# Lower halves of all dense weights on VectorE, RMSNorm scale and shift on ScalarE, and a re-dealt conditioning stream in a two-layer decoder trunk

### Which function is being tuned?

```python
for i in range(DEPTH):                       # 2 layers
    mod = silu(c) @ ada_w[i] + ada_b[i]      # ada_w[i]: 1024 x 6144
    sh1, s1, g1, sh2, s2, g2 = split(mod, 6)
    h = rmsnorm(x, mix_norm_g[i]) * (1.0 + s1) + sh1
    y = chunked_sgu(h, ...) if i % 2 == 0 else retention(h, ...)
    x = x + g1 * y
    h = rmsnorm(x, ffn_norm_g[i]) * (1.0 + s2) + sh2
    y = swiglu(h, ...) if i % 2 == 0 else moe_swiglu(h, ...)   # top 2 of 8 experts
    x = x + g2 * y
return rmsnorm(x, final_norm_g)
```

### What does the change do?

GpSimd no longer splits; VectorE computes all low parts. In the norms ScalarE applies scale and shift (all of it for norms 1 and 2, the first half of each chunk for norm 3), VectorE adds the second chunk's output right after normalising the first, and the reciprocal root takes two instructions fewer. `first_block` waits for each half of the values by itself. FFN step 1 uses banks 4 and 5. Sixteen conditioning units, not twelve, are taken in the FFN, two in each of steps 2 to 9; the retention's input projection takes seven, from block 5 on, not twelve, and its output projection five, not four.

```diff
--- before.py
+++ after.py
@@ -43,7 +43,7 @@
 FFN_ORDER = sorted([(ffn_unit(k, s), k, s) for k in "ABD" for s in range(STEPS)])
-FFN_ADA = {("A", 1): 20, ("B", 1): 21, ("A", 2): 22, **{("B", s): 21 + s for s in range(2, STEPS)}}
+FFN_ADA = {(kind, s): 20 + 2 * (s - 2) + (kind == "B") for s in range(2, 10) for kind in "AB"}
 W_SGU_IN = 0
@@ -80,13 +80,11 @@
         ada(int((k, s) in FFN_ADA))
     split(2)
     for b in range(1, 12):
-        split(1)
-        ada(int(b == 1))
-        split(1)
-        ada(1)
+        split(2)
+        ada(int(b >= 5))
     for j in range(8):
         split(1)
-        ada(int(j % 2 == 0))
+        ada(int(j % 2 == 0 or j == 1))
     return out
@@ -112,9 +110,14 @@
 SPATIAL_BANKS = [(5, 6), (5, 6), (0, 1), (5, 6)]
 ROW_BLOCKS = (0, 2)
-POOL_BLOCKS = (1, 2, 3, 4, 8, 9, 10, 11)
 BLOCK_BANKS = [(0, 1), (2, 4)]
 ADA_BANK = 3
+def ffn_banks(s):
+    return (4, 5) if s == 1 else (0, 1)
 def trunk(nc, t, out):
@@ -444,17 +447,38 @@
                 nc.scalar.activation(warm[:, tables[0]:tables[0] + 1], ones[:, 0:1], ACT.Sqrt)
                 tables[0] += 1
+            def norm_value(k, c, half):
+                act.wait_ge(tr_ready, 4 * k + 2 * c + half + 1)
+                layer, second = divmod(k, 2)
+                for q in range(4):
+                    kt = 4 * half + q
+                    last = nc.scalar.activation(val_t[:, kt, P * c:P * c + P], bank[4 + 2 * c + half][:, P * q:P * q + P],
+                                                ACT.Identity, bias=mods[:, layer, 2 * second, kt:kt + 1],
+                                                scale=mulv[:, kt:kt + 1])
+                last.then_inc(val_ready, 1)
+            def norm_half(k, c, half):
+                norm_value(k, c, half)
+                act.wait_ge(val_ready, 4 * k + 2 * c + half + 1)
+                kts = slice(4 * half, 4 * half + 4)
+                nc.scalar.activation(h_hi[:, kts, P * c:P * c + P], val_t[:, kts, P * c:P * c + P], copy) \
+                    .then_inc(h_hi_ready, 1)
             def norm(k, w):
                 root_table()
                 squares(k, 0)
                 take_root(0, 1)
                 split(w)
-                norm_hi(k, 0)
-                split(w + 1)
+                norm_half(k, 0, 0)
                 squares(k, 1)
                 take_root(1, 2)
-                norm_hi(k, 1)
+                norm_half(k, 0, 1)
+                split(w + 1)
+                norm_half(k, 1, 0)
+                norm_half(k, 1, 1)
             def down_hi(i, psum, free):
@@ -512,7 +536,7 @@
                 if s >= 2:
                     act.wait_ge(t_done, a0 + (s - 1))
                 for c in range(chunks):
-                    b = c if chunks == 2 else s % 2
+                    b = ffn_banks(s)[c] if chunks == 2 else s % 2
                     nc.scalar.activation(tile[:, s % 2, c, :], bank[b][:, 0:256], ACT.Silu).then_inc(silu_done, 1)
             def ffn_hi(s, units, t0, parity, chunks):
@@ -592,8 +616,10 @@
             root_table()
             squares(3, 0)
             take_root(0, 1)
+            norm_value(3, 0, 0)
             squares(3, 1)
             take_root(1, 2)
+            norm_value(3, 1, 0)
             split(W_MOE + 1)
             split(W_MOE + 2)
@@ -695,26 +721,10 @@
                 if j < 2:
                     pool.wait_ge(v_ready, j + 1)
                     load_ln_rows(j + 2)
-            def split(w):
-                n = W_AT[w]
-                pool.wait_ge(units_dve, n)
-                pool.wait_ge(split_hi, w + 1)
-                pool.wait_ge(units_pe, w - SPLIT_RING + 1)
-                nc.gpsimd.tensor_tensor(lo[w % SPLIT_RING][:], raw[n % DENSE_RING][:],
-                                        hi[w % SPLIT_RING][:].bitcast(f32), ALU.subtract).then_inc(units_dve, 1)
             pool.wait_ge(y_blk, 4)
             pool.dma_start(trig[:, 0, 0, :], t["inv_freq"].to_broadcast([P, P])).then_inc(s_invf, 16)
-            split(W_FFN + 1)
-            split(W_FFN + 2)
-            split(W_RET_IN + 1)
-            split(W_RET_IN + 2)
-            split(W_RET_IN + 3)
             pool.wait_ge(h_ready, 12)
             pool.dma_start(decay[:], t["decay"].rearrange("p (h n) -> p h n", h=HEADS)).then_inc(s_decay, 16)
-            for b in POOL_BLOCKS[1:]:
-                split(W_RET_IN + 2 * b + 1)
             pool.wait_ge(x_ready, 6)
             nc.gpsimd.memset(yacc[:, :, :], 0.0).then_inc(yacc_zero, 1)
             nc.gpsimd.memset(pick_t[:, :, :].bitcast(f32), 0.0).then_inc(pick_t_ready, 1)
@@ -816,8 +826,14 @@
             def normalize(k, c):
                 dve.wait_ge(ss_ready, 2 * k + c + 1)
-                rsqrt(ssq[:, c:c + 1], c, c + 1, 1.0 / D_MODEL)
-                V.tensor_scalar(xn[:, c, :], x_sb[:, c, :], rstd[:, c:c + 1], None, ALU.mult).then_inc(xn_ready, 1)
+                var, r, s = rstd[:, c:c + 1], root[:, c:c + 1], step_t[:, c:c + 1]
+                V.tensor_scalar(var, ssq[:, c:c + 1], 1.0 / D_MODEL, EPS, ALU.mult, ALU.add).then_inc(var_ready, 1)
+                roots[0] += 1
+                dve.wait_ge(root_ready, roots[0])
+                link(V.reciprocal(r, r))
+                link(V.scalar_tensor_tensor(out=s, in0=r, scalar=var, in1=r, op0=ALU.mult, op1=ALU.mult))
+                link(V.tensor_scalar(s, s, -0.5, 1.5, ALU.mult, ALU.add))
+                V.tensor_scalar(xn[:, c, :], x_sb[:, c, :], r, s, ALU.mult, ALU.mult).then_inc(xn_ready, 1)
             def norm_scale(k):
@@ -827,23 +843,23 @@
                 link(V.tensor_scalar(mulv[:], mods[:, layer, 2 * second + 1, :], 1.0, None, ALU.add))
                 link(V.tensor_tensor(mulv[:], mulv[:], vecs[:, 8 * k:8 * k + 8], ALU.mult))
-            def norm_values(k, c):
+            def norm_value(k, c, half):
                 layer, second = divmod(k, 2)
-                for half in range(2):
-                    j = 2 * c + half
-                    dve.wait_ge(tr_ready, 4 * k + j + 1)
-                    for q in range(4):
-                        kt = 4 * half + q
-                        last = V.tensor_scalar(val_t[:, kt, P * c:P * c + P], bank[4 + j][:, P * q:P * q + P],
-                                               mulv[:, kt:kt + 1], mods[:, layer, 2 * second, kt:kt + 1],
-                                               ALU.mult, ALU.add)
-                    last.then_inc(val_ready, 1)
-                if k < 3:
-                    for half in range(2):
-                        dve.wait_ge(h_hi_ready, 4 * k + 2 * c + half + 1)
-                        at4 = (slice(None), slice(4 * half, 4 * half + 4), slice(P * c, P * c + P))
-                        V.tensor_tensor(h_lo[at4], val_t[at4], h_hi[at4].bitcast(f32), ALU.subtract).then_inc(h_ready, 1)
+                j = 2 * c + half
+                dve.wait_ge(tr_ready, 4 * k + j + 1)
+                for q in range(4):
+                    kt = 4 * half + q
+                    last = V.tensor_scalar(val_t[:, kt, P * c:P * c + P], bank[4 + j][:, P * q:P * q + P],
+                                           mulv[:, kt:kt + 1], mods[:, layer, 2 * second, kt:kt + 1],
+                                           ALU.mult, ALU.add)
+                last.then_inc(val_ready, 1)
+            def norm_lo(k, c, half):
+                dve.wait_ge(h_hi_ready, 4 * k + 2 * c + half + 1)
+                at4 = (slice(None), slice(4 * half, 4 * half + 4), slice(P * c, P * c + P))
+                V.tensor_tensor(h_lo[at4], val_t[at4], h_hi[at4].bitcast(f32), ALU.subtract).then_inc(h_ready, 1)
             def residual_norm(k, gate, units, w):
@@ -851,16 +867,19 @@
                 dve.wait_ge(first_chunk, k)
                 add_output(gate, 0)
                 normalize(k, 0)
-                if w is not None:
-                    norm_values(k, 0)
                 dve.wait_ge(units_pe, units)
                 add_output(gate, 1)
                 if w is None:
-                    norm_values(k, 0)
-                normalize(k, 1)
-                norm_values(k, 1)
-                if w is not None:
-                    dve.wait_ge(units_dve, W_AT[w + 1] + 1)
+                    norm_value(k, 0, 1)
+                    normalize(k, 1)
+                    norm_value(k, 1, 1)
+                else:
+                    norm_lo(k, 0, 0)
+                    normalize(k, 1)
+                    norm_lo(k, 0, 1)
+                    split(w)
+                    norm_lo(k, 1, 0)
+                    norm_lo(k, 1, 1)
             def down_lo(i, psum):
                 dve.wait_ge(at_hi, i + 1)
@@ -893,9 +912,15 @@
             split(W_SGU_IN)
             mod(3)
             norm_scale(0)
-            norm_values(0, 0)
+            for half in range(2):
+                norm_value(0, 0, half)
+            for half in range(2):
+                norm_lo(0, 0, half)
             split(W_SGU_IN + 1)
-            norm_values(0, 1)
+            for half in range(2):
+                norm_value(0, 1, half)
```

(59 more changed lines are left out.)

### Where does the old version spend its time?

One profiled execution on the slowest core, in us unless ns is written; L12 is line 12 of the kernel. 1 busy time (PEld: TensorE's weight loads), 2 busy tenths in 40 slices (PEclk: granted clock), 3 DMA queues, 4 the chain that ended last, 5 costly groups with the idle time before them and its releaser, 6 DMA issues.

```text
span 1508.7 us, 18952 instructions
## 1 busy us (share of the span) xinstructions
PE 1396.2 (93%) x6295; PEld 1134.9 (75%) x6295; DVE 1265.3 (84%) x1483; ACT 833.9 (55%) x752; POOL 96.7 (6%) x46
## 2 busy tenths in 40 slices
PE   4898977999978999978999999999999999999994
PEld 1687756888857777767888888888888888888883
DVE  6999777666779946877989999899898988989985
ACT  1452333334333335444767777677776777776762
POOL 0026020000023122000000000000000000000000
PEclk8899988999989999978999999999999999999997
DMA  9998656677636765854999999999999999999941
GB/s 319 355 352 251 224 168 223 210 242 246 228 123 221 262 227 181 281 193 150 362 344 344 370 336 350 355 336 370 340 348 366 329 360 350 342 369 332 352 178 43
DMA packets 296307, 427.36 MB, mean 283 GB/s; under 512 B 16528, under 2 KB 220312, under 8 KB 296256
## 3 DMA queue, kind: packets, MB, share of 16 engines
q1 hardware_dynamic: 295440, 424.04, 82.7%
q0 software_dynamic: 816, 2.69, 0.7%
HBM read 425.64 MB, written 1.05 MB: 283 GB/s over the span
## 4 chain that ended last, share of the span: by engine, by line
PE 78%; DVE 13%; issue 3%; ACT 3%; SPq 1%; DMA 1%; DVEq 0%; ACTq 0%
PE bank L1266 16%; PE bank L1268 16%; PE bank L1267 16%; PE bank L1284 7%; PE bank L1286 7%; PE bank L1285 7%; DVE acc L778 3%; PE bank L1549 2%; DVE lo L755 2%; PE bank L1443 1%; DVE val_t L838 1%; DVE x_sb L876 1%; ACT hi L422 1%; SPq L338 1%; PE bank L1557 1%
## 5 line engine op out<-in xcount | busy, mean ns | idle before, releaser
L1144 DVE TENSOR_TENSOR lo<-raw,hi 128x2048 fp32r<-128x2048 f32 x261 | 594.9, 2291 | 70.2 <-ACT hi L422 62.4
L422 ACT ACTIVATE hi<-raw 128x2048 fp32r<-128x2048 f32 x261 | 500.5, 1921 | 137.9 <-PE bank L1268 106.4
L1266 PE MATMUL bank<-hi,h_hi 128*128 128x512 f32 x1200 | 480.1, 400 | 36.3 <-DVE h_lo L846 16.3
L1267 PE MATMUL bank<-lo,h_hi 128*128 128x512 f32 x1200 | 473.7, 395 | 0.0
L1268 PE MATMUL bank<-hi,h_lo 128*128 128x512 f32 x1200 | 473.3, 394 | 0.0
L1266 PEld LDWEIGHTS bank<-hi,h_hi 128*128 128x128 f32 x1200 | 229.3, 191 | 89.4 <-DVE h_lo L846 18.0
L416 ACT ACTIVATE hi<-raw 128x2048 fp32r<-128x2048 f32 x92 | 175.7, 1916 | 185.9 <-PE bank L1268 113.4
L1268 PEld LDWEIGHTS bank<-hi,h_lo 128*128 128x128 f32 x1200 | 229.2, 191 | 48.8
L1267 PEld LDWEIGHTS bank<-lo,h_hi 128*128 128x128 f32 x1200 | 229.2, 191 | 48.2 <-issue 1.7
L1284 PE MATMUL bank<-hi,a_hi 128*128 128x512 f32 x568 | 232.2, 409 | 6.0 <-DVE a_lo L972 3.1
L755 DVE TENSOR_TENSOR lo<-raw,hi 128x2048 fp32r<-128x2048 f32 x80 | 186.6, 2340 | 46.1 <-ACT hi L416 46.1
(11 more groups left out here) (174 smaller groups left out, 780.4 us busy)
## 6 DMA issues: line engine op xcount, KB each, us to landing
raw<-in_moe_w_gate_up SPq DMA_DIRECT2D x352, 512.0 KB, 6.2
raw<-in_moe_w_down SPq DMA_DIRECT2D x88, 1024.0 KB, 7.4
raw<-in_ada_w SPq DMA_DIRECT2D x48, 1024.0 KB, 5.3
raw<-in_ret_w_in SPq DMA_DIRECT2D x24, 1024.0 KB, 5.8
raw<-in_ffn_w_gate_up SPq DMA_DIRECT2D x44, 512.0 KB, 4.9
raw<-in_sgu_w_in SPq DMA_DIRECT2D x16, 1024.0 KB, 14.6
raw<-in_ffn_w_down SPq DMA_DIRECT2D x11, 1024.0 KB, 5.0
raw<-in_sgu_w_out SPq DMA_DIRECT2D x8, 1024.0 KB, 4.9
```

The costliest lines, as they stand in the source:

```text
L422: nc.scalar.activation(hi[w % SPLIT_RING][:], raw[k][:], copy).then_inc(split_hi, 1)
L1144: V.tensor_tensor(lo[w % SPLIT_RING][:], raw[k][:], hi[w % SPLIT_RING][:].bitcast(f32), ALU.subtract).then_inc(units_dve, 1)
L1266: mm(bank[b][:], ah, wh[:, cols], start=kt == 0, stop=False)
L1267: mm(bank[b][:], ah, wl[:, cols], start=False, stop=False)
```

### How long did it take before?

| what | value |
|---|---|
| time, median of 3 | 1508.87 us |
| the profiled execution's own time, and its span | 1510.44 us, 1508.7 us |
| TensorE (PE) busy | 1396.2 us, 93% |
| VectorE (DVE) busy | 1265.3 us, 84% |
| ScalarE (ACT) busy | 833.9 us, 55% |
| GpSimd (POOL) busy | 96.7 us, 6% |
| mean DMA rate | 283 GB/s |
| share of the chain that ended last | PE 78%, DVE 13%, ACT 3%, issue 3% |

### What did the forecast say?

TensorE was taken as full mid-stage and idle at stage edges behind VectorE. Waits saved, less 3 us for low parts, gave 28.4 us; 4 more for the clock, 3 charged for a fuller VectorE: 1479 us, 8 in 10 between 1466 and 1493.

### Did it help?

The kernel now needs 2.3% less time.

The changed kernel takes 1474.38 us (median of 4 runs, 1473.35 to 1476.54) against 1508.94 us for the one before (4 runs in the same comparison, 1507.46 to 1510.6). The ratio is 0.9771, 95% interval 0.9756 to 0.9787. The forecast was 1479 us, 1466 to 1493.

A forecast was written before the change was run, and what follows sets the result against it.

The forecast's parts named there:

- the five kinds of wait: Between 150 and 710 us, TensorE idle at stage edges behind VectorE: 42.2 us of waits in the kernel before.
- GpSimd's part: Norms 1 and 2: a 512-column residual add beside a GpSimd split takes 4.62 us, about 0.7 elsewhere.
- Second chunk early: Norms 1 and 2: normalised rows come about 10 us earlier, two 5.0 us waits on xn nearly vanish: 9.5 us.
- First h_lo: Norms 1 and 2: first h_lo 2.7 us earlier each, scaling on ScalarE and half a chunk enough: 5.4 us.
- Own banks for FFN step 1: FFN step 1: its own banks remove the waits on fact, 7.8 us.
- Retention's waits on lo: Retention's first blocks: less conditioning and contention, a 2.3 us low part more; some 5 of 6.6 us go.
- The charge of 1.5 us per norm: Second unit's low part, done by VectorE between the norm's steps: a cost of 3 us, 1.5 per norm.
- The shorter root chain: Norms' reciprocal root chain, made shorter: saves 1.2 us in all.
- a fuller VectorE: VectorE takes on more work: a charge of 3 us against the gain.
- Norm 3: In norm 3 the change saves 2.5 of its 6.0 us of waits.
- the clock: Granted clock, 0.7 to 0.9 around the norms, a little higher with shorter idle stretches: 4 us more saved.
- The strongest way to the other side: Nearly full VectorE delays eight loaded FFN steps and late retention blocks 2 to 3 us each: about 1513 us; slower 0.04.

### Why was the prediction right, and where its sizes were off?

**The main cause.** TensorE stood idle at the edges of the stages because VectorE handed over late what it waits for, the normalised rows above all, and most stops brought matmuls at the lower clock behind them. The change removes or shortens the stops: the five kinds of wait on VectorE that the prediction named went from 42.2 to 16.2 us. Three of its parts, undone one at a time in the changed kernel, cost 10.9 us (the order of VectorE in norms 1 and 2), 5.2 us (scale and shift on ScalarE) and 4.6 us (own banks for FFN step 1). A fourth, GpSimd silent, put alone into the old kernel, gives 12.7 us. These four add to 33.4 us, against 34.6 measured; each is uncertain by some 3 us and they were measured from two ends, so the agreement is no proof that they are independent. For the two smallest the 95% interval only touches that of the changed kernel, though each of their four times lies above each of its four. The wait for each half of the first rows by itself, the shorter root chain and the changes in norm 3 were not run alone. The new deal of conditioning units gives nothing that can be measured: with the old deal the kernel took 1472.9 us against 1474.4, with overlapping intervals.

**GpSimd's part, right in mechanism and place.** The prediction took a residual add of 4.62 us beside a GpSimd split (the subtraction that makes a weight unit's low part) as a sign of contention between the two engines. With one GpSimd split put back into each of norms 1 and 2, an add of 0.69 us took 4.87 us and the kernel 5.3 us more. In four of the old retention blocks one instruction of the rotation was caught in the same way, while those that read one tile from PSUM were not (VectorE's timeline of the kernel before):

```profile
452.86 0.42 DVE L1028 TENSOR_TENSOR rope<-bank,trig 128x256 f32<-128x256 f32 x1
453.32 3.31 DVE L1029 TENSOR_TENSOR rope<-rope,rope_tmp 128x256 f32<-128x256 f32 x1
456.66 0.42 DVE L1030 TENSOR_TENSOR rope_tmp<-bank,trig 128x256 f32<-128x256 f32 x1
```

with GpSimd's split, from the same kernel's GpSimd timeline, running from 451.72 to 456.34 us:

```profile
451.72 4.62 POOL L704 TENSOR_TENSOR lo<-raw,hi 128x2048 fp32r<-128x2048 f32 x1 [16.08 <-ACT hi L416]
```

The Trainium skill, page "SBUF — State Buffer", section "Who interferes with whom", states this: a VectorE instruction with two SBUF inputs contends with a GpSimd instruction that reads SBUF, as its second input comes through the shared read interface. By that rule, the trace agrees: the caught instructions are those with two SBUF inputs, and the ones with a PSUM input run through at 0.42 or 0.68 us. That is why twelve more low parts cost VectorE almost nothing: its busy time in the old kernel with GpSimd silent rose by 2.1 us, where twelve parts of 2.3 us are 27.6. Two caught adds (4.62 and 4.60 us, not 0.69) and four caught rotation steps (3.31 to 4.14 us, not 0.42) make 21.3 us of the 25.5 that it got back.

**Second chunk early: 9.5 us for the waits on xn, the normalised rows, right.** They fell from 12.3 to 1.7 us, by 10.6. The two long ones were 4.46 and 5.02 us; the prediction called both 5.0.

**First h_lo, the low part of the scaled rows, 2.7 us earlier per norm: 5.4 us, about right.** The waits on it fell by 4.4 us, from 4.75 to 2.55 us in each of norms 1 and 2. In the old kernel with GpSimd silent they were 3.69 us, so about 1.1 us of each 2.2 came with the contention. ScalarE scales half a chunk in 1.5 us, four instructions, a little more than VectorE's 1.37. It gains by leaving VectorE free for the second chunk's add meanwhile: with the scaling back on VectorE the waits on h_lo were 8.5 us, not 5.1, and the kernel took 5.2 us more.

**Own banks for FFN step 1: 7.8 us, right as a total, wrong in its cause.** The waits on fact, the multiplication that frees the shared banks, are gone. But with step 1 back in the shared banks only 4.7 us of them returned. The prediction put all 7.8 on the banks and did not ask what stood ahead of that multiplication: in the old kernel VectorE did a conditioning unit of 3.25 us just before it, and the new deal had moved that unit. That this unit is the other 3.1 us fits the rows; no run isolated it.

**Retention's waits on lo, the low part of a weight unit: about 5 of 6.6 us, right.** They fell to one of 1.3 us. The prediction counted the moved conditioning units and the contention together. With GpSimd silent in the old kernel and nothing else changed they fell to 3.0 us, so contention was the larger part.

**The charge of 1.5 us per norm** for the second unit's low part was 1.9 us, a wait that now stands in each of norms 1 and 2. In the kernel with step 1 in the shared banks it was 0.33 us, because matmuls at the lower clock ahead of it hid the rest. **The shorter root chain**, 1.2 us in all: the chain with the normalising behind it takes 1.88 us, not 2.14; no run isolated it.

**The late retention: a fuller VectorE was charged 3 us, and there it cost 4.6.** At the retention's output projection VectorE works without a pause from 565.8 to 587.9 us and TensorE waits. The chain that ended last in the changed kernel, in order of time (start us, us, what):

```profile
573.20 0.60 DVE mods L823
573.80 2.20 DVE lo L765
576.00 2.44 DVE acc L788 x7
...
579.08 2.29 DVE lo L765
581.37 0.61 DVE a_lo L886
582.12 0.77 PE bank L1303
582.88 0.43 PE bank L1304
```

TensorE stood for 5.79 us, and its matmuls then took 0.43 us where 0.23 is the pace at the higher clock. The low part of the stage's activations (a_lo), 0.61 us of work, waits behind a conditioning unit and a weight split. Waits on a_lo rose from 2.8 to 7.4 us; with the old deal of conditioning units they were 3.3. Moving this low part ahead was not tried.

**Norm 3: 2.5 us forecast, 1.5 measured.** From its first residual add to the first gathered low part the old kernel takes 36.2 us, the new one 34.8. Waits on val_t, the scaled values, fell only from 6.0 to 4.3 us. The trace suggests why: ScalarE now scales the second chunk before it splits a weight unit, VectorE waits 1.12 us for that split, and the router's arithmetic stands behind it. No run isolated this.

**The terms that were mis-sized: the clock, and the idle time the other way.** The sum had 25.4 us for waits and charges and 4 us for the clock. In the profiled executions TensorE's idle time over the whole span fell by 19.3 us, 6.1 less than that, and its busy time for the same number of matmuls by 14.6, 10.6 more. The two misses have opposite signs, so that the total came within 4.6 us is partly luck. That the clock's term was far too small does not hang on one execution: in the five kernels that undo one part of the change each, TensorE's busy time is 9.0 to 15.1 us below the old kernel's.

In the old kernel stops of 4.75, 4.46 and 5.50 us within 32 us gave a granted clock of 0.83 in two windows of 25 us, and the stops of 2.55 and 1.92 us in the changed one gave 1.00. With the order of the norms undone the waits on xn were 6.4 us longer and the granted clock between 195 and 235 us was 0.87 against 1.00; in the FFN and the retention together TensorE was idle only 1.8 us longer, but its matmuls took 9.8 us more. The Trainium skill, page "TensorE: Matmul & The Clock Gate", section "HAM oscillation — how this bites in real kernels", describes stops that put the array back to its lower clock each time. The trace agrees for the stops of 3.19 to 6.34 us at norm 1 in these kernels, each followed by matmuls at the lower clock. After the stop of 2.55 us it went either way: the clock stayed up in the changed kernel and fell in three others in which TensorE did the same work up to there.

**The strongest way to the other side did not come.** It had VectorE, nearly full, holding back each FFN step that takes two conditioning units, by 2 to 3 us each, which would have taken the whole gain. TensorE was full there in every window from 225 to 400 us, and VectorE was busy 18 to 23 us of 25. With sixteen conditioning units in place of twelve the FFN stage is 1.8 us longer.

### What carries over to other kernels?

Where a fast engine waits at the edge of a stage, look at the order in which the slower engine serves the pieces: work for the second piece that needs nothing from the first belongs in the time in which another engine handles the first. Price a stop of TensorE with the matmuls behind it: undoing the order of the norms left TensorE idle 1.8 us longer and busy 9.8 us longer in the two stages. Before reading such a split from one trace, compare it with the traces of other kernels that share the stop: the same stop can leave the clock up or not. An instruction handed to GpSimd is not free when VectorE reads two SBUF tiles beside it: look for VectorE instructions that take several times their usual duration, and compare their end with GpSimd's.

### What did the runs show of the hardware?

The stretched VectorE instruction ends within 0.6 us after GpSimd's, whatever its own length: adds of 0.69 us took 4.62 and 4.87 us, and a rotation step of 0.42 us took 3.31. VectorE instructions with a PSUM input beside the same GpSimd instruction kept their 0.42 and 0.68 us. Twelve parts of 4.56 us on GpSimd, 54.8 us of its time, saved VectorE about 2 us of busy time and cost the kernel 12.7. TensorE's matmuls of 512 columns behind one and the same stop of 2.55 us took 0.39 us in one profiled execution and 0.63 us, the lower clock, in three others.
